# A decoder layer on eight cores: squares and evictions on either engine, K and V weights loaded uncast and cast on chip

### What does this kernel compute?

```python
h = rmsnorm(x, g_mix_pre)                       # x: (4, 8192, 1024) fp32
a_val, a_gate, q, k, v, f_logit = split(h @ w_in)   # w_in: 1024 x 2568, 8 heads of 64
u = a_val * sigmoid(a_gate)                     # 512 channels
conv_out = silu(layernorm(causal_depthwise_conv(u, width=31)))
c = cumsum(log_sigmoid(f_logit + b_forget))     # per head
p = softmax(causal(q @ k.T / 8 + c[t] - c[s]))
attn_out = p @ v
x = x + rmsnorm(concat(conv_out, attn_out) @ w_out, g_mix_post)
h = rmsnorm(x, g_ffn_pre)
y = (silu(h @ w_gate) * (h @ w_up)) @ w_down    # 1024 -> 2816 -> 1024
x = x + rmsnorm(y, g_ffn_post)
```

### Which lines change?

K and V weights go as plain fp32 copies on ScalarE's queue into a ring of four staging buffers, are cast to bf16 by VectorE (K) and ScalarE (V and the logits), and pieces 4 to 7 are asked for as the first four are cast. The second chunk's x is asked for after the whole first loop, behind weight pieces 6 and 7. A helper chooses, for the squares of x and for the evictions of K, V and Q, the engine that the cost model says is done sooner, if by more than 2 us. The load of the convolution output is split from that of the attention output and is put one FFN group earlier. In the cost model a DMA is slower and lands 2.4 instead of 1.0 us after its transfer.

```diff
-        self.t = ... / (260000.0 if out.dtype == in_.dtype else 190000.0)
+        self.t = ... / (220000.0 if out.dtype == in_.dtype else 170000.0)
...
-            self.landed[op.semkey] = self.wire[eng] + 1.0
+            self.landed[op.semkey] = self.wire[eng] + 2.4
...
+SQ_EDGE = 2.0
+EV_EDGE = 2.0
...
+    def either(act, dve, reads, writes, usual, edge):
+
+        t = {}
+        for e, fn in (("act", act), ("dve", dve)):
+            c = _Cost(e)
+            fn(c)
+            t[e] = max(P.free[e], P.ready(e, reads, writes)) + c.t
+        other = "dve" if usual == "act" else "act"
+        e = other if t[other] + edge < t[usual] else usual
+        P.op(e, act if e == "act" else dve, reads=reads, writes=writes)
+
+    def square(out, in_, reads, writes):
+        either(... AF.Square ..., ... tensor_tensor(out=out, in0=in_, in1=in_, op=ALU.mult), reads, writes, "act", SQ_EDGE)
+
+    def evict(out, in_, reads, writes, scale=1.0):
+        either(... AF.Copy, scale ..., ... tensor_copy or tensor_scalar ..., reads, writes, "dve", EV_EDGE)
...
     def norm_sq(i):
-        ... P.op("act", ... AF.Square ...) for k in range(8)
+        ... square(sq[:, k, :], xs[:, k, :], [xs.keys[k]], [sq.keys[k]]) for k in range(8)
...
     def raw_in(i, k):
-        if i + 1 < NRAW:
-            ld("sp", xs, ..., xT_d[i + 1, ...], reads=winKV.keys[min(5 + k // 2, 7):min(6 + k // 2, 8)] if i == 0 else (), ...)
+        if 0 < i < NRAW - 1:
+            next_x(i + 1, k)
...
     p_raw, i == 0:
             raw_in(0, k)
+            wcast(k)
...
+        if i == 0:
+            for k in range(8):
+                next_x(1, k, wst[2 if k < 2 else 3].keys)
         norm_tail(4, r, 1.0 / D)
...
-        def wk(k, a, lo, hi, key, sem):
-            P.dma("pool", lambda e: e.dma_start(out=winKV[:, k:k + 1, a:a + hi - lo], in_=win_d[:, k:k + 1, lo:hi]), ...)
+    wst = [Buf(f"wst{i}", [128, DIN - C_K], F32, 1, [u4.off + i * 4128]) for i in range(4)]
+        def piece(k):
+            ld("act", wst[k % 4], wst[k % 4][:], win_d[:, k, C_K:DIN], ...)
+        def wcast(k):
+            W = wst[k % 4]
+            P.op("dve", ... tensor_copy(out=winKV[:, k, 0:512], in_=W[:, 0:512]) ...)
+            P.op("act", ... activation(out=winKV[:, k, 512:1032], in_=W[:, 512:1032], func=AF.Copy, scale=1.0) ...)
+            if k < 4:
+                piece(k + 4)
         for k in range(8):
             ld("sp", xs, xs[:, k:k + 1, :], xT_d[0, :, k:k + 1, :], ...)
+            if k < 4:
+                piece(k)
-        for k in range(8):
-            wk(k, 0, C_K, DIN, winKV.keys[k:9 + k:8], ...)
...
     p_kv: evictions of K and V; p_own: eviction of Q
-        P.op("dve", ... tensor_copy / tensor_scalar ...)
+        evict(...)
...
     f_stream, inside the FFN of chunk j
+                    if fg == 4:
+                        f_loadc(j + 1)
                     if fg == 5:
                         yield ("need", j + 1)
                         flush("n2")
+                        f_load(j + 1)
...
-                        f_load(j + 1)
```

More of the change, by code:

```diff
@@ L91, in dma_start @@
     def dma_start(self, out, in_):
-        self.t = out.shape[0] * _n(out) * (4 if F32 in (out.dtype, in_.dtype) else 2) / (260000.0 if out.dtype == in_.dtype else 190000.0)
+        self.t = out.shape[0] * _n(out) * (4 if F32 in (out.dtype, in_.dtype) else 2) / (220000.0 if out.dtype == in_.dtype else 170000.0)
 class Prog:
@@ L473, in mm @@
         P.op("pe", lambda e: e.matmul(out, lhsT=lhsT, rhs=rhs, start=start, stop=stop, **kw), reads=reads, writes=[wkey])
+    def either(act, dve, reads, writes, usual, edge):
[8 more added lines that the diff above has]
+    def square(out, in_, reads, writes):
+        either(lambda e: e.activation(out=out, in_=in_, func=AF.Square), lambda e: e.tensor_tensor(out=out, in0=in_, in1=in_, op=ALU.mult),
+               reads, writes, "act", SQ_EDGE)
+    def evict(out, in_, reads, writes, scale=1.0):
+        either(lambda e: e.activation(out=out, in_=in_, func=AF.Copy, scale=scale),
+               (lambda e: e.tensor_copy(out=out, in_=in_)) if scale == 1.0 else
+               lambda e: e.tensor_scalar(out=out, in0=in_, scalar1=scale, scalar2=None, op0=ALU.mult), reads, writes, "dve", EV_EDGE)
     fneed = []
@@ L591, in norm_sq @@
         bulk_flush("x")
-        defer("sq", [(lambda k=k: P.op("act", lambda e: e.activation(out=sq[:, k, :], in_=xs[:, k, :], func=AF.Square),
-                                       reads=[xs.keys[k]], writes=[sq.keys[k]]), [xs.keys[k]], "act") for k in range(8)])
+        defer("sq", [(lambda k=k: square(sq[:, k, :], xs[:, k, :], [xs.keys[k]], [sq.keys[k]]), [xs.keys[k]], "act") for k in range(8)])
     def raw_in(i, k):
@@ L599, in raw_in, with next_x @@
              reads=[xs.keys[k]] + vecs.keys, writes=[H.keys[k]])
-        if i + 1 < NRAW:
-            ld("sp", xs, xs[:, k:k + 1, :], xT_d[i + 1, :, k:k + 1, :], reads=winKV.keys[min(5 + k // 2, 7):min(6 + k // 2, 8)] if i == 0 else (),
-               keys=[xs.keys[k]], sem=("xs0", k))
+        if 0 < i < NRAW - 1:
+            next_x(i + 1, k)
+    def next_x(i, k, reads=()):
+        ld("sp", xs, xs[:, k:k + 1, :], xT_d[i, :, k:k + 1, :], reads=reads, keys=[xs.keys[k]], sem=("xs0", k))
     def rows(r):
@@ L634, in logits, with p_raw @@
                 reads=[PB(bf_)] + vecs.keys + r.keys, writes=zt.keys)
-    def p_raw(i, idle):
+    def p_raw(i, wcast):
         own, j, H, r = i % 2 == 1, i // 2, hT[i % 3], RAW[i]
@@ L889, in build_program @@
     u4h = u4h[:3] + (Buf("uh", [128, 4, HN], BF16, 1, hcur),)
+    wst = [Buf(f"wst{i}", [128, DIN - C_K], F32, 1, [u4.off + i * 4128]) for i in range(4)]
+    assert wst[3].off + wst[3].size <= u4.off + u4.size
     cwb = Buf("cwb", [128, 8, 16], F32, 1, hcur)
@@ L895, in wl @@
             P.dma("pool", lambda e: e.dma_start(out=W[:, :, a:a + hi - lo], in_=win_d[:, :, lo:hi]), reads=reads, writes=W.keys, sem=("win", name))
-        def wk(k, a, lo, hi, key, sem):
-            P.dma("pool", lambda e: e.dma_start(out=winKV[:, k:k + 1, a:a + hi - lo], in_=win_d[:, k:k + 1, lo:hi]), writes=key, sem=sem)
+        def piece(k):
+            ld("act", wst[k % 4], wst[k % 4][:], win_d[:, k, C_K:DIN], sem=(kring[k % 4].name, k // 4))
+        def wcast(k):
+            W = wst[k % 4]
+            P.op("dve", lambda e: e.tensor_copy(out=winKV[:, k, 0:512], in_=W[:, 0:512]), reads=W.keys, writes=[winKV.keys[k]])
+            P.op("act", lambda e: e.activation(out=winKV[:, k, 512:1032], in_=W[:, 512:1032], func=AF.Copy, scale=1.0), reads=W.keys, writes=[winKV.keys[8 + k]])
+            if k < 4:
+                piece(k + 4)
         ld("act", vecs, vecs[:], vecs_d)
@@ L901, in p_stream @@
             ld("sp", xs, xs[:, k:k + 1, :], xT_d[0, :, k:k + 1, :], keys=[xs.keys[k]], sem=("xs0", k))
+            if k < 4:
+                piece(k)
         P.op("dve", lambda e: e.memset(ones_bf[:], 1.0), writes=ones_bf.keys)
         P.op("dve", lambda e: e.memset(pt[0][:, 0, :], 0.0), writes=pt[0].keys)
-        for k in range(8):
-            wk(k, 0, C_K, DIN, winKV.keys[k:9 + k:8], (x1[k // 4].name, "i", k % 4))
         ld("act", tri, tri[:], cst_d[:, 1, :])
@@ L923, in p_stream @@
         for i in range(NRAW):
-            yield from p_raw(i, idle)
+            yield from p_raw(i, wcast)
             if i == 2:
@@ L981, in p_kv @@
             yield from proj_T(H, winKV, hp * 128, b, "k")
-            P.op("dve", lambda e, b=b, hp=hp: e.tensor_copy(out=kst[:, hp, :, i % 2, :], in_=pb[b][:].rearrange("p (a t) -> p a t", a=2)),
-                 reads=[PB(b)], writes=[kst.keys[2 * hp + i % 2]])
+            evict(kst[:, hp, :, i % 2, :], pb[b][:].rearrange("p (a t) -> p a t", a=2), [PB(b)], [kst.keys[2 * hp + i % 2]])
             if hp == 1 and i == 4:
@@ L1003, in p_kv @@
                              lambda k: WK["v"](k) + [H.keys[k]], b)
-            P.op("dve", lambda e, b=b, tb=tb: e.tensor_copy(out=W[:, :, V0 + tb, 0:64], in_=pb[b][:].rearrange("p (h d) -> p h d", h=NH)),
-                 reads=[PB(b)], writes=W.keys)
+            evict(W[:, :, V0 + tb, 0:64], pb[b][:].rearrange("p (h d) -> p h d", h=NH), [PB(b)], W.keys)
             if (own and j > 1 and tb == 0 and not last) or (i == NCH - 2 and tb == 3):
@@ L1012, in p_kv @@
         if i == NCH - 2:
+            f_loadc(0)
             f_load(0)
@@ L1031, in p_own @@
                 continue
-            P.op("dve", lambda e, b=b, hp=hp: e.tensor_scalar(out=qst[:, hp, :], in0=pb[b][:], scalar1=0.125, scalar2=None, op0=ALU.mult),
-                 reads=[PB(b)], writes=[qst.keys[hp]])
+            evict(qst[:, hp, :], pb[b][:], [PB(b)], [qst.keys[hp]], 0.125)
             if hp == 0 and not last and i > 1:
@@ L1095, in resid, with f_loadc @@
         return f
+    def f_loadc(j):
+        ld("sp", cv, cv[:], conv_s[:, j * CH:(j + 1) * CH].rearrange("(c p) t -> p c t", p=128), reads=[("conv_s", j, cb) for cb in range(4)])
     def f_load(j):
```

(1 more changed line is left out.)

### What did one profiled run look like?

The page is one execution under the profiler, slowest core; times in us unless marked ns, Lnnn a source line. Parts: engine busy times, 40 slices in busy tenths (PEclk is TensorE's granted clock), DMA queues, the critical chain, the costliest instruction groups (busy, mean ns, idle before and its releaser), DMA issues.

```text
span 2388.9 us, 53898 instructions; the slowest of 8 cores (2376.9 to 2388.9 us)
## 1 busy us (share of the span) xinstructions
PE 2246.5 (94%) x19812; PEld 1083.4 (45%) x19812; DVE 1057.9 (44%) x1708; ACT 1576.4 (66%) x1401; POOL 491.4 (21%) x865
## 2 busy tenths in 40 slices
PE   8898998999999798999999999999999999999997
PEld 3443444444444344444444444444444444444444
DVE  4746556455544533434244242425324242544554
ACT  3255766776776776777777777777777777772321
POOL 0431331313222101230131122023012201301000
PEclk9999999999999899999999999999999999999998
DMA  7985765867759767457445645644564564455553
GB/s 176 205 180 130 202 158 152 201 142 193 176 126 203 165 163 194 109 154 213 124 131 166 192 120 149 207 122 129 171 194 109 150 202 126 125 150 182 147 180 108
DMA packets 231165, 383.77 MB, mean 161 GB/s; under 512 B 35072, under 2 KB 158208, under 8 KB 228864
## 3 DMA queue, kind: packets, MB, share of 16 engines
q1 hardware_dynamic: 195056, 295.87, 43.5%
q0 software_dynamic: 35424, 84.34, 17.2%
q10 hardware_dynamic: 432, 0.11, 0.0%
HBM read 350.19 MB, written 72.02 MB: 177 GB/s over the span
## 4 chain that ended last, share of the span: by engine, by line
PE 71%; ACT 11%; issue 6%; DVE 5%; DMA 4%; POOL 1%; SPq 1%; DVEq 0%; ACTq 0%; POOLq 0%
PE pbig L473 71%; ACT s_pt L1372 5%; DMA s_xs<-xT 1%; ACT s_sq L592 1%; ACT L489 1%; DVE s_vst L767 1%; SPq L438 1%; ACT s_pt L1377 1%; DMA u_s<-s_ust 1%; POOL s_ssA L514 1%; ACT s_rstd L489 1%; DMA s_qr<-q_s 1%; DMA s_kr<-k_s 1%; POOL s_pt L1381 1%; DVE s_hT L573 1%
## 5 line engine op out<-in xcount | busy, mean ns | idle before, releaser
L1372 ACT ACTIVATE s_pt<-pbig,s_bias 128x2048 bf16<-128x2048 f32 x512 | 1006.2, 1965 | 413.1 <-PE pbig L473 398.1
L473 PE MATMUL pbig<-s_h,s_wr 128*128 128x512 bf16 x2816 | 668.5, 381 | 6.0 <-DVE s_sa L1161 6.0
L473 PEld LDWEIGHTS pbig<-s_h,s_wr 128*128 128x128 bf16 x2816 | 253.0, 98 | 365.0 <-issue 108.2
L473 PEld LDWEIGHTS pbig<-s_vr,s_pt 128*128 128x128 bf16 x8832 | 344.5, 98 | 156.5 <-issue 35.3
L473 PE MATMUL pbig<-s_vr,s_pt 128*128 128x65 bf16 x8832 | 365.6, 194 | 13.3 <-DVE s_atok L1412 6.7
L473 PE MATMUL pbig<-s_qr,s_kr 64*128 64x512 bf16 x1024 | 308.0, 381 | 46.9 <-ACT s_pt L1372 27.7
L1161 DVE SCALAR_TENSOR_TENSOR s_sa<-s_th,pbig 128x512 f32<-128x512 f32 x176 | 120.9, 687 | 481.6 <-ACT s_th L1160 421.5
L473 PE MATMUL pbig<-s_qw,s_kr 64*128 64x512 bf16 x1024 | 309.4, 382 | 0.0
L1381 POOL TENSOR_SCALAR_AFFINE_SELECT s_pt<-s_pt 128x128 bf16<-128x128 bf16 x256 | 88.1, 344 | 846.7 <-ACT s_pt L1377 799.2
L473 PE MATMUL pbig<-s_actA,s_wr 128*128 128x512 bf16 (+1 forms) x1072 | 253.7, 370 | 1.6 <-DVE s_sa L1161 1.1
L514 POOL TENSOR_TENSOR s_ssA<-s_ssA,s_sqr 128x512 f32<-128x512 f32 x91 | 123.5, 1357 | 445.3 <-ACT s_sqr L507 441.6
(11 more groups left out here) (175 smaller groups left out, 2261.1 us busy)
## 6 DMA issues: line engine op xcount, KB each, us to landing
s_wr<-wg_b SPq DMA_DIRECT2D x88, 512.0 KB, 4.3
s_wr<-wu_b SPq DMA_DIRECT2D x88, 512.0 KB, 4.5
s_wr<-wd_b SPq DMA_DIRECT2D x128, 352.0 KB, 3.3
s_vr<-v_s SPq DMA_DIRECT2D x288, 130.0 KB, 3.5
s_kr<-k_s SPq DMA_DIRECT2D x448, 64.0 KB, 3.8
s_xs<-xT POOLq DMA_DIRECT2D x48, 512.0 KB, 7.2
s_u<-u_s POOLq DMA_DIRECT2D x32, 540.0 KB, 11.3
s_x<-xT POOLq DMA_DIRECT2D x32, 512.0 KB, 6.9
```

The lines of the kernel that those rows point to most:

```text
L473: P.op("pe", lambda e: e.matmul(out, lhsT=lhsT, rhs=rhs, start=start, stop=stop, **kw), reads=reads, writes=[wkey])
L1372: P.op("act", lambda e: e.activation(out=p[:], in_=pbig[:, 0:4, :], func=AF.Exp, bias=bias[:, c, h:h + 1], scale=1.0), reads=bk + bias.key ...
```

### How long did it take before?

| | |
|---|---|
| median of 3 runs | 2392.04 us (2391.91 to 2393.94) |
| the profiled execution's own time | 2390.47 us |
| its span on the slowest core | 2388.9 us |
| TensorE busy | 2246.5 us (94%) |
| ScalarE busy | 1576.4 us (66%) |
| VectorE busy | 1057.9 us (44%) |
| GpSimd busy | 491.4 us (21%) |
| chain that ended last | TensorE 71%, ScalarE 11%, issue 6%, VectorE 5%, DMA 4% |

### What happened to the run time?

About level: a run takes 0.37% less time than it did.

The changed kernel took 2384.01 us (median of 5 runs, 2382.2 to 2387.12) against 2393.94 us (2391.91 to 2395.62) of the kernel before beside it: ratio 0.9963, 95% interval 0.995 to 0.9976, so about 9 us faster. A span is the time from a core's first to its last instruction. In the profiled executions that mean fell from 2383.8 to 2375.2 us, by 8.6 us. For the changed kernel it is 7.4 us (5 runs against 37). Where the two figures differ, the one over the runs counts.

The account below looks back on a forecast made before the run. The prediction took TensorE (94% busy) to bound the kernel, so only its waits could be won. It summed +1 us for the opening and -6 us for the rest to -5 us: 2387 us, range 2378 to 2396.

Parts of the forecast that it names:

- Evictions: TensorE's waits for evictions of V on VectorE: 3.6 us, to be taken away in part by the choice of engine.
- Squares: TensorE's waits for squares on ScalarE: 5.7 us, to be taken away in part by the choice of engine.
- Waits for exponentials: TensorE waits 34.4 us for exponentials; squares moved off ScalarE were to let some of them start earlier.
- Opening: Kernel start, loading x and fp32 K and V weights: was to end -1 to +2 us later, taken as +1.
- The feared slow case: Opening's uncast stream gets only 187 GB/s: 6.3 MB take 34 us, opening ends about 9 us later, kernel about 2397 us.
- Load of the convolution output: TensorE's 5.5 us of waits for this load, to be taken away in part by loading one group earlier.
- The term that was mis-sized: The rest after the opening: 6 us gained from shorter TensorE waits, including earlier exponentials.
- the 14.8 us that it listed: TensorE's waits after the opening: 5.7 us squares, 3.6 us V's evictions, 5.5 us convolution output's load; perhaps half to two thirds removable.
- the shuffle the prediction allowed for: Longer assumed landing and slower assumed copies reshuffle the static order, adding or removing a few us anywhere.

### Why was the prediction right, and where its sum was not?

The time was forecast to fall by 5 us, to 2387 us, within 2378 to 2396; it fell by about 9, to 2384.

**Main cause.** Two parts of about the same size add up. All times in this paragraph are means of the eight cores' spans over all runs of a kernel, each against the kernel before, with a standard error of 0.7 to 0.8 us. One part is the choice of engine: with all else of the change kept and squares and evictions on their usual engines the kernel is 3.8 us faster (ratio 0.9981, 0.9962 to 0.9999); with 11 squares on VectorE and 8 evictions of K and V on ScalarE, and TensorE's order left as it was, 9.3 us (ratio 0.9963, 0.995 to 0.9976). So 19 operations moved between engines are worth 5.5 us, with a standard error of about 1. The new order alone, with the usual engines, gives 3.0 us, nothing beyond the 3.8: the time comes from a shorter queue at the right moment, not from a better plan for TensorE. The full change, which also reorders TensorE, is 7.4 us faster in this mean (about 9 on the slowest core), so the new order may even give some 2 us back; that is within two standard errors. The other part, the 3.8 us, comes for the most part from the convolution output's earlier load, as said below.

**Evictions: as forecast.** The prediction took 3.6 us of waits for V's evictions on VectorE for removable. They fell to 0.1 us in the mean of eight cores, from 3.3 (to 1.4 with the engines moved and the order of before). The trace shows why: with the evictions on VectorE, while chunk 5's V was projected, VectorE had no gap and TensorE waited 2.38 us for one bank, with ScalarE idle for 6.65 us. The Trainium skill's page "VectorE: DVE Perf Modes", section Specifications, says that ScalarE sits closer to PSUM than VectorE; the trace agrees in direction, 0.59 to 0.61 us for a 128x512 eviction on ScalarE and 0.68 to 0.69 us on VectorE, but the 0.08 us, eight times, are 0.6 us and not what was won. The place in the queue is.

**Squares: right sign, wrong reason.** The prediction expected the 5.7 us of waits for squares on ScalarE to shrink. They grew: to 10.4 us on the slowest core after, and in the mean of eight cores, with the opening's squares counted in, from 9.0 to 12.5 us. They follow TensorE's order and not the engine: in the four kernels with a new order they are 12.5 to 15.7 us, also where ScalarE executes every square, and in the four with the old order or nearly that 9.0 to 10.2 us. With the evictions put back on VectorE and only the squares choosing, the kernel was still 6.6 us faster over its runs, against 3.8 without any choice, so the squares seem to bring time, but not at the place named; where, is not shown. Waits for exponentials, which the prediction expected to fall with them, went from 43.5 to 39.6 us in the full change.

**Opening: right.** The forecast was that uncast weights, read at the same rate and written as fp32, would end the opening between 1 us earlier and 2 us later. The DMA engines, as full as before (share 1.01 against 1.02), wrote 290 instead of 187 GB/s, and the first chunk's sum of squares was read at 31.1 instead of 30.1 us in the mean of eight cores. Over the six profiled kernels with uncast weights that mean lies at 29.4 to 31.1 us, over the two with cast weights at 29.3 and 30.1 us: a cost of about 0.7 us, no larger than the spread. The feared slow case, an uncast stream at 187 GB/s and 9 us lost, did not come. (Its 34 us against 23.5 would have been 10.5 us and not 9; the 2397 us given for it follow from 10.5.)

**Load of the convolution output: as forecast, with a new wait behind it.** The prediction took 5.5 us of waits for this load, 4.0 us in the mean of eight cores, for removable in part. They are gone, but the attention output, loaded next, is now waited for: 0.6 us before, 3.1 us after. Net that is 1.5 us. At the two places where the convolution output is read the lead over the kernel before grows by twice as much, 3.1 us (1.8 near 930 us and 1.3 near 2190), and the clock withheld around them fell too, from 3.8 to 1.9 us per core, which makes 3.4 us with the waits. In all six profiled kernels with the earlier load the lead grows there, by 2.7 to 5.1 us; in the kernel with the engines' choice alone, its load left where it was, it shrinks by 0.6 us.

**The term that was mis-sized.** The sum put 6 us to waits. By its own rows that was low: half to two thirds of the 14.8 us that it listed are 7.4 to 9.9 us, and no reason is given for less. Measured, all of TensorE's waits together fell by 6.0 us in the mean of eight cores, from 121.0 to 115.0. That this is the number of the sum is luck, as waits for squares grew and the attention output's came up. What the sum left out is the clock: after waits TensorE runs for stretches at 1.2 instead of 2.4 GHz (granted clock 0.5). Adding up each such stretch times the share of the clock withheld gives 32.2 us per core before and 27.3 after. Between the change without the choice and the kernel with the engines alone, whose TensorE order is the same, waits fall by 3.4 us and this sum by 3.4, together about the 6.6 us between the two profiled executions. It does not explain everything: with the new order alone the sum fell to 27.4 us, and the time did not follow. The assumed landing time and DMA speed were not the shuffle the prediction allowed for: with the choice taken out TensorE's order is that of the kernel before, matmul for matmul.

### What carries over to other kernels?

When TensorE waits for an eviction, look at what stands ahead of it in that engine's queue and whether the other engine is idle in those microseconds; a few operations placed by the queue at that moment (19 of the 220 that the helper decides here) can do what an average share of busy time (66% and 45%) would not suggest. A load that is moved ahead uncovers the one behind it, so follow the whole chain of loads that one consumer needs. And where a change also reorders a planned program, replay the old plan with the new engines and the new plan with the old engines before crediting either.

### What did the runs show of the hardware that was not expected?

At a full DMA share (1.02 and 1.01) the opening wrote 187 GB/s with the weights cast from fp32 to bf16 in the transfer and 290 GB/s with them copied plainly, x beside them as fp32 both times, and it ended within about 1 us of the same time either way: taking the cast out of the transfer neither freed nor cost the stream anything that can be measured here. Short waits cost more than their length where the granted clock falls afterwards: with TensorE's order the same, on one core, the stretch from 290 to 325 us held 290 matmuls at a mean clock of 0.95, after a wait of 1.89 us and a fall to half, and 306 at 1.00, after a wait of 1.37 us and no fall (the same 84 of 128x512 in both; the 16 more are of other shapes), in the same busy time.
